# Reordering the next chunk's projection takes inside an attention loop

## The diff under test

`REST` gets a new order: the first Q take moves from behind the second V take to the place ahead of the first V take, and the third V take moves from ahead of the last Q take to behind it. On VectorE, in an iteration that has both, the store of a K, Q or Z take comes ahead of the product of a finished query tile with its Z gate.

```diff
-REST = [('k', 0), ('v', 0), ('k', 1), ('k', 2), ('k', 3), ('v', 1), ('q', 0), ('q', 1),
-        ('q', 2), ('v', 2), ('q', 3), ('z', 0), ('z', 1), ('v', 3), ('z', 2), ('z', 3)]
+REST = [('k', 0), ('q', 0), ('v', 0), ('k', 1), ('k', 2), ('k', 3), ('v', 1), ('q', 1),
+        ('q', 2), ('q', 3), ('v', 2), ('z', 0), ('z', 1), ('v', 3), ('z', 2), ('z', 3)]
...
             if 2 <= n < NT + 2:
                 dve_as(e, n - 2)
-            if n >= 3 and SEQ[(n - 3) % NS][1] == 0 and n - 3 < NT:
-                dve_y1(e, n - 3)
             t, _, _ = fill_step(n - 2)
             if t in act_at:
                 dve_take(e, t)
+            if n >= 3 and SEQ[(n - 3) % NS][1] == 0 and n - 3 < NT:
+                dve_y1(e, n - 3)
             t = v_taken(n - 1)
             if t is not None:
                 dve_vo(e, t)
```

## The computation

```python
def stick_breaking_attention(q, k, v):          # (B, H, S, d): 16 heads of 64, S = 2048
    for blk in range(S // Q_BLOCK):
        ...
        logits = jnp.einsum('bhtd,bhsd->bhts', q[:, :, t0:L], k[:, :, :L]).astype(jnp.float32) * SB_SCALE
        mask = s_idx < t_idx
        log_keep = jnp.where(mask, jax.nn.log_sigmoid(-logits), 0.0)
        later = lax.cumsum(log_keep, axis=log_keep.ndim - 1, reverse=True) - log_keep
        log_a = jax.nn.log_sigmoid(logits) + later
        a = jnp.where(mask, jnp.exp(log_a), 0.0)
        outs.append(jnp.einsum('bhts,bhsd->bhtd', a.astype(v.dtype), v[:, :, :L]))
...
k_all, v_all = jnp.split(rms_norm(x, kv_norm) @ w_kv, 2, axis=-1)
k_sh = rms_norm(split_heads(k_all), k_norm);  v_sh = split_heads(v_all)
q, z = jnp.split(rms_norm(x, b_norm[j]) @ b_w_in[j], 2, axis=-1)
q = rms_norm(split_heads(q), b_q_norm[j])
o = stick_breaking_attention(q, k_sh, v_sh)     # then merged over heads
x = x + (o * jax.nn.silu(z)) @ b_w_out[j]
```

## Baseline

| | |
|---|---|
| median of the runs | 1190.33 us |
| runs | 1190.33, 1190.21, 1245.11 us |
| profiled execution | 1189.13 us |
| its span, slowest core | 1188.1 us (cores 1184.0 to 1188.1) |
| busy TensorE / VectorE / ScalarE | 1064.5 / 933.4 / 871.1 us |
| busy GpSimd | 175.5 us |

### Profiler output for the unedited kernel

One profiled execution on the slowest core, in us unless ns is written; L12 is line 12 of the kernel. 1 busy time (PEld: TensorE's weight loads), 2 busy tenths in 40 slices (PEclk: granted clock), 3 DMA queues, 4 the chain that ended last, 5 costly groups with the idle time before them and its releaser, 6 DMA issues.

```text
span 1188.1 us, 21962 instructions; the slowest of 8 cores (1184.0 to 1188.1 us)
## 1 busy us (share of the span) xinstructions
PE 1064.5 (90%) x5888; PEld 435.3 (37%) x5888; DVE 933.4 (79%) x1212; ACT 871.1 (73%) x1211; POOL 175.5 (15%) x224
## 2 busy tenths in 40 slices
PE   4879999998989989889889889889989888999997
PEld 1324434443444333333333333333333332333443
DVE  4766877433549999999999999999999999996332
ACT  2433332357649999999999999999999998995222
POOL 2004554276400000000000000000000000002335
PEclk9979999999989999999999999999999998999999
DMA  8997666541010000000000000000000006301223
GB/s 162 213 243 169 164 162 157 137 113 19 1 28 1 19 25 13 2 18 19 1 19 12 8 19 10 10 19 10 10 19 10 2 2 106 64 1 45 79 73 116
DMA packets 67334, 68.36 MB, mean 58 GB/s; under 512 B 38672, under 2 KB 55056, under 8 KB 66320
## 3 DMA queue, kind: packets, MB, share of 16 engines
q1 hardware_dynamic: 63040, 44.06, 13.6%
q0 software_dynamic: 3744, 22.55, 9.9%
q10 hardware_dynamic: 432, 0.35, 0.2%
HBM read 66.41 MB, written 16.78 MB: 70 GB/s over the span
## 4 chain that ended last, share of the span: by engine, by line
PE 40%; DVE 19%; ACT 17%; issue 17%; DMA 3%; POOL 1%; DVEq 1%; ACTq 1%; SPq 0%; POOLq 0%
ACT E L872 9%; PE ps L552 8%; PE ps L506 8%; DVE E L1115 5%; DVE ab L1131 4%; PE ps L616 4%; PE ps L532 3%; PE ps L630 3%; PE ps L647 3%; PE ps L581 3%; DMA Win<-a_w_in 3%; DVE U L1109 3%; ACT spb L883 2%; PE ps L549 2%; PE ps L672 2%
## 5 line engine op out<-in xcount | busy, mean ns | idle before, releaser
L872 ACT ACTIVATE E<-ps 128x1024 f32<-128x1024 f32 (+1 forms) x320 | 306.4, 958 | 24.1 <-PE ps L634 18.4
L1115 DVE SCALAR_TENSOR_TENSOR E<-E,U 128x1024 f32<-128x1024 f32 (+1 forms) x160 | 177.8, 1111 | 8.2 <-ACT E L872 4.8
L630 PE MATMUL ps<-QT,KT 64*128 64x512 bf16 (+1 forms) x640 | 120.3, 367 | 48.1 <-ACT E L872 42.3
L883 ACT ACTIVATE spb<-E 128x1024 bf16<-128x1024 f32 (+1 forms) x160 | 159.8, 999 | 4.7 <-DVE E L1115 4.5
L506 PE MATMUL ps<-xh,Win 128*128 128x512 bf16 x512 | 121.0, 392 | 12.2 <-DVE xh L989 9.1
L672 PE MATMUL ps<-ab,Vt 128*64 128x512 bf16 (+1 forms) x704 | 124.4, 365 | 0.2 <-DVE ab L1125 0.2
L647 PE MATMUL ps<-spb,cstb 128*128 128x256 bf16 (+1 forms) x384 | 89.2, 328 | 23.5 <-ACT spb L883 16.1
L1109 DVE TENSOR_SCALAR U<-E 128x1024 f32<-128x1024 f32 (+1 forms) x160 | 100.7, 629 | 2.9 <-ACT E L872 2.8
L366 POOL DMA_DIRECT2D xh<-b_w_out x1 | 0.6, 567 | 671.9 <-PE ps L581 671.9
L1125 DVE SCALAR_TENSOR_TENSOR ab<-E,gb_y 128x1024 bf16<-128x1024 f32 x67 | 82.0, 1224 | 18.4 <-ACT gb_y L898 15.6
L389 POOL TENSOR_SCALAR wsb<-wst,vecs_sb 128x256 bf16<-128x256 f32 x128 | 75.8, 595 | 134.2 <-DMA wst<-w_kv 97.4
(11 more groups left out here) (102 smaller groups left out, 1778.6 us busy)
## 6 DMA issues: line engine op xcount, KB each, us to landing
wst<-w_kv SPq DMA_DIRECT2D x64, 128.0 KB, 3.2
wst<-b_w_in SPq DMA_DIRECT2D x64, 128.0 KB, 3.1
outT<-xT_sb SPq DMA_DIRECT2D x32, 256.0 KB, 2.2
xT_sb<-xT POOLq DMA_DIRECT2D x3, 2048.0 KB, 53.0
Win<-a_w_in POOLq DMA_DIRECT2D x8, 512.0 KB, 19.9
xT_sb<-xT SPq DMA_DIRECT2D x4, 512.0 KB, 9.4
Wout<-a_w_out POOLq DMA_DIRECT2D x1, 2048.0 KB, 46.9
Wgate<-ple_gate_w POOLq DMA_DIRECT2D x1, 2048.0 KB, 74.0
```

Of the source, the lines that this page charges most:

```text
L630: ins = e.matmul(ps[:, h, lo:TT], KT2[c % 2][p0:p0 + 64, sk * 256 + par:sk * 256 + 256:2], QT2[c % 2][p0:p0 + 64, qt * TT + lo:(qt + 1) * ...
L872: e.activation(out=dst[:, :, lo:TT], in_=ps[:, 0:2, lo:TT], func=AF.Exp).then_inc(a_e, 1)
L883: e.activation(out=spb[n % 2][:, :, lo:TT], in_=E1[n % 2][:, :, lo:TT], func=AF.Ln).then_inc(a_sp, 1)
L1115: e.scalar_tensor_tensor(E1[n % 2][:, :, lo:TT], E1[n % 2][:, :, lo:TT], 1.0, U0[:, :, lo:TT], ALU.add, ALU.mult).then_inc(v_p, 1)
```

## On the chip

The edit saved 0.51% of the run time.

The changed kernel takes 1184.76 us against 1190.06 us (medians of 12 runs each): a ratio of 0.9949, 95% interval 0.9937 to 0.9962, so 4.5 to 7.5 us less. Three slow runs of the changed kernel (1247 to 1287 us, with a granted clock of 0.83 to 0.92 on one die) and one of the kernel before (1245 us) are left out of the ratio, and the means of the others are 1183.9 and 1189.9 us, 6.0 us apart. Its profiled execution took 1182.42 us, and its slowest core spans 1181.4 us, against 1188.1 us before.

What follows compares the result with a forecast made beforehand. VectorE and ScalarE were taken as both nearly full (82.54 and 83.05 of 86 us). 1.35 less 0.3 us is 1 us a chunk, 6 us in six; about two thirds, 4 us, gave 1186 us, range 1179 to 1192.

Steps and rivals of the forecast that it cites:

- no work is removed: In the loop, the change removes no work from VectorE or ScalarE and only moves it between iterations.
- the bound on the gain: VectorE's idle time, about 3.5 us in 86, is nearly all that can be won: some 22 us over roughly 540 us.
- full-sized steps with three passes: Such steps, where VectorE waits for ScalarE, fall from five to two a chunk: three times about 0.45 us, 1.35 us.
- both its terms: Per chunk, 1.35 us won at three full-sized steps, and about 0.3 us given back where shifted passes exceed VectorE's work.
- the 0.52 us that it gave for a pass: On ScalarE, one pass costs 0.52 us from start to start.
- carrying over between iterations: An engine may lag and catch up by part of an iteration, so about two thirds of 6 us is taken: 4 us.
- The way to the slower side: First Q's statistics matmul on TensorE waits behind the K store, ahead of the cumulative sums: 1 us a chunk, 1196 us.
- the later gate product: On VectorE, it also holds back the next product with V; part of the slower case of 1196 us.

## Afterwards

### Why the time fell by half a per cent, and what the prediction had right and wrong

**The main cause.** Which of VectorE and ScalarE sets the pace changes from iteration to iteration (an iteration is the time from one P product of VectorE to the next). Where takes follow each other and the step is full-sized, ScalarE has four operations of the attention and three passes to make, 5.13 us from one first exponential to the next, while VectorE's own work with a store is 4.67 us; without a store VectorE needs 4.00 us, and ScalarE without passes 3.66 us. So where ScalarE is overfilled VectorE waits, and where it has room the room is not used. The old order had three passes and a store in iterations 5, 10 and 15 of the 20; the new one has two passes and no store there, and 5.15, 4.91 and 5.15 us became 4.00, 4.00 and 4.01 us. Iterations 4, 9 and 14 give two passes away and get the two copies of a V take on VectorE (0.67 us): they became 0.66, 0.71 and 0.67 us longer. Iterations 3 and 13 get the store of a Q take for such copies, right behind three passes: 0.46 and 0.52 us longer. Iterations 6, 11 and 16, whose passes and store stay as many, became 0.23 to 0.34 us shorter, as ScalarE comes into them with less of a lag. VectorE's work is the same in sum, and its waiting fell. A chunk fell from 90.87 to 89.85 us; six chunks make the 6.1 us. That ScalarE's passes are the cause is shown by shortening them from 512 to 32 columns in both orders: the gain of 1.02 us a chunk then turned into a loss of 0.48 us (86.83 us with the old order, 87.31 us with the new).

**That no work is removed: right; the bound on the gain: too low.** VectorE's own work is about 85.4 us a chunk in both kernels, by start-to-start times. The prediction took what VectorE's busy time leaves, 3.5 us in 86, for nearly all that can be won, 22 us in all. But its records run past the next start and hide waiting: from start to start it waits about 5.5 us a chunk of the kernel before, some 33 us in six chunks (an estimate from these two numbers). With the passes shortened and the old order a chunk fell by 4.0 us, 24 us in six, more than that bound. The gain of the change, 0.5%, is far below either.

**That the gain comes from full-sized steps with three passes: right, but both its terms were too small.** The prediction took 1.35 us a chunk for three such steps fewer and 0.3 us given back elsewhere. By VectorE's waits in each iteration (start to start, less its own work) iterations 5, 10 and 15, which lost their triples, gave 1.2 us, and the steps right behind them, 6, 11 and 16, another 0.8 us, which the prediction didn't count: 2.0 us. Iterations 3, 9, 13 and 14 took back 1.0 us, nearly all in 3 (0.50 to 0.96 us) and 13 (0.17 to 0.69 us). That the difference, 1.02 us, meets the 1.05 us of the prediction's sum is luck: two errors cancel. A smaller slip: the 0.52 us that it gave for a pass is the third pass; the first two cost 0.47 and 0.48 us.

**That carrying over between iterations eats a third of it: wrong.** The prediction cut 6 us to 4 us because an engine may lag and catch up. The measured 1.02 us a chunk, 6.1 us in six, shows no such discount. Carrying over exists: iteration 9 of the kernel before, which the prediction called one without a take, held two passes, more than ScalarE can do in 4.00 us, and still took VectorE's own 4.00 us. But a lag is also paid for later: iteration 6 took 4.74 us behind the full set of passes in iteration 5, and 4.47 us with the new order, where that set is gone. So 1186 us was forecast and 1184.76 us measured, and the step that made the difference is this discount.

**The way to the slower side: it exists, but costs nothing in the full kernel.** The prediction feared that the statistics matmul of a Q take, standing behind the store of the take before it, would delay the cumulative sums, by 1 us a chunk. In the changed kernel the statistics come early enough: in the two iterations with a moved Q take, 3 and 13, the cumulative sums begin 0.25 us after ScalarE's logarithm has ended, on every core and in every chunk, and 0.63 us (first Q) and 0.41 us (last Q, medians) after the statistics matmul has begun, where right behind it is 0.23 us. The 0.46 and 0.52 us that these two iterations lost are ScalarE's lateness (its logarithm follows a pass without a gap), the term of the sum above that was put at 0.3 us. With the passes short the logarithm comes earlier and the chain shows: the new order then costs 0.48 us a chunk, most of it at the last Q, where the statistics matmul waits 0.34 us for the store and VectorE then 0.37 us for the gate exponential. Moving the last Q ahead of the third V take pays little: with that swap alone taken back, a chunk took 90.03 us, so that the first Q's move is worth 0.84 us and the swap 0.18 us.

**The store ahead of the gate product: of little account.** The prediction left it out of its sum and feared that the later gate product would hold back the next product with V. With the new order but VectorE's program as before, the kernel took 1185.26 us, and a chunk 0.04 us more than in the changed kernel, in the one iteration where the statistics matmul of the first Q then came last.

### To carry to other kernels

Where two in-order engines are both some 96% busy, neither the busy shares nor the list of waits tells what a reordering is worth; add up, iteration by iteration, the larger of the two engines' work, from start-to-start times, before and after. Here that sum (ScalarE: an exponential 0.90 us, a logarithm 0.95, three passes 1.47, a half-sized operation 0.48 to 0.65) comes to an estimated 91.0 to 91.1 us a chunk before and 90.0 to 90.3 after, and 90.87 and 89.85 us were measured; a single iteration can be 1 us off, as a lag is paid for a step later. Put an extra task where both engines have the room, and look at short iterations last: they have room by work, but the chain through the other engines doesn't shorten with them. To test such a reading, shorten the suspected work in both orders and see whether the difference between them goes.

### Of the hardware, not expected

The length of an iteration repeats more exactly than the run: a chunk of the kernel before took 90.73 to 90.87 us on all 8 cores in five of the six chunks (91.3 us in the first), and the same chunk agrees to 0.02 us between the cores. So a change of 0.18 us a chunk could be read from one profile, where the ratio of runs has an interval of 0.3%. A pass on 32 columns is also far from free: 0.12 us from start to start for the third pass (668.37 to 668.49 us on one core with short passes) against 0.52 us on 512 columns. A straight line through these two gives an estimated 0.09 us that don't depend on the columns. The Trainium skill ("Perfetto Trace Analysis", section "Optimizing Scalar/DVE Operations") states some 93 ns of overhead for each ScalarE instruction on SBUF, and these two rows agree.
